# The output projection accumulated beside the SSD mixer, router logits from the raw residual, and one weight load for all token blocks of an expert

### What does this kernel compute?

```python
m_l = _ada(cond_lat, ada_w[i], ada_b[i])            # 6 vectors of 1024, from 1024 x 6144 weights
mix_l = jnp.concatenate([fourier_mixer(pl[0], four_w[i]), s5_l, gla_l, ssd_l], axis=-1)
x_lat = x_lat + m_l[2] * (mix_l @ w_out[i])         # 256 x 1024 @ 1024 x 1024
h_l = _modulate(_rmsnorm(x_lat, norm_ffn_g[i]), m_l[3], m_l[4])
f_l = moe_ffn(h_l.reshape(-1, D_MODEL), ...)
x_lat = x_lat + m_l[5] * f_l
return _rmsnorm(x_lat, final_g)

# in moe_ffn
logits = (h @ router_w + router_b)
top_logit, top_idx = lax.top_k(logits, TOP_K)
gu = xb @ w_gu[e] + b_gu[e]                         # 1024 x 2048 weights of expert e, 8.4 MB
act = (up + 1.0) * gate * jax.nn.sigmoid(SWIGLU_ALPHA * gate)
return act @ w_dn[e] + b_dn[e]                      # 1024 x 1024 weights, 4.2 MB
```

### Which lines change?

- The output projection is taken by row blocks of `w_out` (256 rows, both halves of a mixer's output) and accumulates in PSUM banks 4 to 7. The three blocks of Fourier, S5 and GLA are issued between the products of the SSD states (`sds0` to `sds6`), which then have banks 0 to 3 only; the first block waits until the eight banks used before `sds0` are empty. The block of the SSD mixer comes when its result is ready.
- The router's weights are multiplied by the norm's gain ahead of time (`rwg`), the shift's share of the logits is computed as a row (`cB`), and the logits and the sums of squares are computed from the raw residual in four groups of 32 partitions of one bank. A product with `fold` turns them to token rows; the inverse root (GpSimd, two numbers a token row) is applied there.
- The token rows `h2TM` come from products of `xT` with diagonal tables of the gain, scaled by ScalarE, and the shift is added by GpSimd.
- The loop of loads runs over the experts that have tokens, not over the items: further items of an expert use the weights that lie in the arena. Three lists (rank of an item's expert, active experts, first item of each) come from the routing's tables.
- The first seven blocks of the stream are loaded into the seven slots of the mixers' data, the modulation weights are loaded by rows (4 KB in one piece for 1 KB), `c` and `c_ctx` are turned ahead of the other parameters, and VectorE norms `x` ahead of two exponentials.

```diff
+SLOT_OF = [FR + n if n < NAHEAD else (n - NAHEAD) % FR for n in range(len(STREAM))]
+BEFORE = [[m for m in range(n) if SLOT_OF[m] == SLOT_OF[n]] for n in range(len(STREAM))]
...
+FOUR_FROM = [name for name, _ in BANKED].index("sds0")
...
-                    src = {"ada": ada, "win": win, "wout": wout}[kind]
-                    c0 = WCOL[b] if kind == "win" else 256 * b
-                    sp.dma_start(dst, src[:, :, c0:c0 + 256]).then_inc(done, 16)
+                    if kind == "ada":
+                        dst = adaview(n)
+                        src = ada[:, 2 * (b % 4):2 * (b % 4) + 2, D * (b // 4):D * (b // 4 + 1)]
+                    elif kind == "win":
+                        src = win[:, :, WCOL[b]:WCOL[b] + 256]
+                    else:
+                        dst = adaview(n)
+                        src = wout[:, 2 * b:2 * (b + 1), :]
+                    sp.dma_start(dst, src).then_inc(done, 16)
...
-            n_items = sp.value_load(ids[0:1, NI:NI + 1], min_val=2, max_val=NI - 3)
-            with sp.Fori(1, n_items) as it:
-                e = sp.value_load(ids[0:1, bass.ds(it + 1, 1)], min_val=0, max_val=NE - 1)
+            n_active = sp.value_load(ids[0:1, AT_ACTIVE:AT_ACTIVE + 1], min_val=2, max_val=NE)
+            with sp.Fori(1, n_active) as x:
+                e = sp.value_load(ids[0:1, bass.ds(x + AT_EXPERT, 1)], min_val=0, max_val=NE - 1)
+                first = sp.value_load(ids[0:1, bass.ds(x + AT_FIRST, 1)], min_val=1, max_val=NI - 3)
                 for c in range(0, NSLOT, 2):
                     if c + 1 == KT - 1:
-                        sp.wait_ge(S("gu_full"), it)
+                        sp.wait_ge(S("gu_full"), first)
                     elif c + 1 == NSLOT - 1:
-                        sp.wait_ge(S("d_full"), it)
+                        sp.wait_ge(S("d_full"), first)
                     else:
-                        sp.wait_ge(slot_read, (NSLOT - 2) * (it - 1) + (NSTREAM + c + 2 - (c + 1) // KT))
+                        sp.wait_ge(slot_read, (NSLOT - 2) * (first - 1) + (NSTREAM + c + 2 - (c + 1) // KT))
...
+            pool.wait_ge(S("ms_ready"), 1)
+            pool.tensor_tensor(r2, ms, neghalf[:, 0:1].to_broadcast([P, 2]), ALU.pow).then_inc(S("r2_ready"), 1)
+            for a in range(2):
+                pool.wait_ge(S("z_scaled"), 2 * (a + 1))
+                pool.tensor_tensor(h2TM[:, a, :], h2TM[:, a, :], shB, ALU.add).then_inc(S("h2_ready"), 1)
...
-            ring.wait_emptied(act, "par")
+            ring.wait_emptied(act, "cnd")
...
+            act.wait_ge(S("g2_ready"), 1)
+            for k in range(KT):
+                ins = nc.scalar.activation(diag[:, k, :], ident, ACT.Identity, scale=g2[:, k:k + 1])
+            ins.then_inc(S("diag_ready"), 1)
...
+                act.wait_ge(S("x2_ready"), k + 1)
+                nc.scalar.activation(xsq[:, k, :], xT[:, k, :], ACT.Square).then_inc(S("xsq_ready"), 1)
+            copy_out("lgs", lgs, bank("lgs")[:, 0:NLAT])
+            act.wait_ge(S("r2_ready"), 1)
+            act.wait_ge(S("z_full"), 1)
             for i in range(4):
-                act.wait_ge(S("x2_ready"), 2 * (i + 1))
-                nc.scalar.activation(xsq[:, 2 * i:2 * i + 2, :], xT[:, 2 * i:2 * i + 2, :],
-                                     ACT.Square).then_inc(S("xsq_ready"), 1)
-            root("ss2", mixT[:, 0, :], 1.0 / D)
-            for i in range(4):
-                copy_out(f"h2{i}", h2TM[:, :, 256 * i:256 * (i + 1)], bank(f"h2{i}").rearrange("p (a n) -> p a n", a=2))
+                a, h = divmod(i, 2)
+                nc.scalar.activation(h2TM[:, a, 512 * h:512 * (h + 1)], psum[:, 4 + i, :], ACT.Identity,
+                                     scale=r2[:, a:a + 1]).then_inc(S("z_scaled"), 1)
...
-            exponential(dt_, ldt)
-            link(mul(zr, lre, dt_))
-            link(mul(zi, lim_, dt_))
-            exponential(ex, zr)
             dve.wait_ge(rstd_ready, 1)
             ring.wait_filled(dve, "xraw3")
             for i in range(4):
                                       ALU.mult)
             ins.then_inc(xn_ready, 1)
+            exponential(dt_, ldt)
+            link(mul(zr, lre, dt_))
+            link(mul(zi, lim_, dt_))
+            exponential(ex, zr)
...
+            gain(g2.unsqueeze(2), mod[:, 32:40, 0:1], R_GFFN)
+            dve.sem_inc(S("g2_ready"), 1)
+            dve.wait_ge(S("router_in"), 32)
+            ring.wait_emptied(dve, "fW")
+            link(mul(rwg, rw, g2.unsqueeze(2).to_broadcast([P, KT, NE])), "rwg_ready")
+            ring.wait_filled(dve, "cB")
+            emptied(add(cB, bank("cB")[:, 0:NE], rbias), "cB")
...
-                ring.wait_filled(dve, f"wo{i}")
-                for o in (2 * i, 2 * i + 1):
-                    ins = v.scalar_tensor_tensor(xT[:, o, :], bank(f"wo{i}")[:, NLAT * (o % 2):NLAT * (o % 2) + NLAT],
-                                                 mod[:, 16 + o, 0:1], xT[:, o, :], ALU.mult, ALU.add)
-                    if o % 2 == 0:
-                        link(ins, "x2_ready")
-                emptied(ins, f"wo{i}")
-                dve.sem_inc(S("x2_ready"), 1)
-                counts["x2_ready"] += 1
-            g2 = tiny[:, 60:68].unsqueeze(2)
-            gain(g2, mod[:, 32:40, 0:1], R_GFFN)
-            ring.wait_emptied(dve, "ss2")
-            link(v.reciprocal(mixT[:, 0, :], mixT[:, 0, :]))
-            link(mul(h2T, xT, mixT[:, 0:1, :].to_broadcast([P, KT, NLAT])))
-            for k in range(KT):
-                ins = v.tensor_scalar(h2T[:, k, :], h2T[:, k, :], g2[:, k, :], mod[:, 24 + k, 0:1], ALU.mult, ALU.add)
-            link(ins, "h2T_ready")
+            for o in range(KT):
+                dve.wait_ge(S("wo_full"), o // 2 + 1)
+                v.scalar_tensor_tensor(xT[:, o, :], psum[:, 4 + o // 2, NLAT * (o % 2):NLAT * (o % 2 + 1)],
+                                       mod[:, 16 + o, 0:1], xT[:, o, :], ALU.mult, ALU.add).then_inc(S("x2_ready"), 1)
...
+            lgb = bank("lg")[:, 0:128].rearrange("p (a x) -> p a x", a=2)
+            link(v.tensor_scalar(ms, lgb[:, :, 32], 1.0 / D, EPS, ALU.mult, ALU.add), "ms_ready")
+            dve.wait_ge(S("r2_ready"), 1)
+            for a in range(2):
+                ins = v.scalar_tensor_tensor(lg[:, a, :], lgb[:, a, 0:NE], r2[:, a:a + 1], cB, ALU.mult, ALU.add)
+            emptied(ins, "lg")
...
-                    for k in range(KT // 2):
-                        for o in range(2):
-                            for h in range(2):
-                                q = 32 * (2 * o + h)
-                                kk = KT // 2 * h + k
-                                ins = mm(b[q:q + 32, P * blk:P * (blk + 1)], cond[:, kk, :],
-                                         sview(n)[:, kk, P * o:P * (o + 1)], start=(k == 0),
-                                         stop=(k == KT // 2 - 1), skip_group_check=True)
+                    for a in range(2):
+                        k = 2 * blk + a
+                        for q in range(4):
+                            ins = mm(b[32 * q:32 * (q + 1), 0:256], cond[:, k, :],
+                                     adaview(n)[:, a, 256 * q:256 * (q + 1)], start=(k == 0), stop=(k == KT - 1),
+                                     skip_group_check=True)
...
+            def shift(k):
+                return mod[:, 24 + k, 0:1].to_broadcast([P, P])
+            for i in range(2):
+                b = start(f"shB{i}")
+                for j in range(4):
+                    ins = mm(b[:, P * j:P * (j + 1)], shift(4 * i + j), ident, start=True, stop=True)
+                ring.mark_filled(ins)
+            b = start("cB")
+            for k in range(KT):
+                ins = mm(b[:, 0:NE], shift(k), rw[:, k, :], start=(k == 0), stop=(k == KT - 1))
...
+            def wo_part(b_, o):
+                n = AT[("wout", b_)]
+                for k in (2 * b_, 2 * b_ + 1):
+                    ins = mm(psum[:, 4 + o // 2, NLAT * (o % 2):NLAT * (o % 2 + 1)],
+                             adaview(n)[:, k % 2, P * o:P * (o + 1)], mixT[:, k, :], start=(k == 0 and o % 2 == 0),
+                             stop=(k == KT - 1), skip_group_check=True)
+                return ins
+            def wo_block(b_):
+                wait_slot(AT[("wout", b_)])
+                for o in range(KT):
+                    ins = wo_part(b_, o)
+                ins.then_inc(slot_read, 1)
+            def sds(n):
                 b = start(f"sds{n}")
                 for d in range(2):
                     a, h = chunk_at(n, d)
                     ins = mm(b[:, 256 * d:256 * (d + 1)], BTM[:, a, h, :], xdec[:, a, d, :], start=True, stop=True)
                 ring.mark_filled(ins)
+            ring.wait_emptied(pe, "xt3")
+            for n in range(4):
+                sds(n)
+            for name in ring.names[FOUR_FROM - 8:FOUR_FROM]:
+                ring.wait_emptied(pe, name)
+            ring.wait_emptied(pe, "fW")
+            pe.wait_ge(S("gla_done"), 1)
```

(146 more changed lines are left out.)

96 lines of the change are left out of this document (49 added, 47 removed).

### Where does the old version spend its time?

The page is one execution under the profiler, slowest core; times in us unless marked ns, Lnnn a source line. Parts: engine busy times, 40 slices in busy tenths (PEclk is TensorE's granted clock), DMA queues, the critical chain, the costliest instruction groups (busy, mean ns, idle before and its releaser), DMA issues.

```text
span 1385.6 us, 17011 instructions
## 1 busy us (share of the span) xinstructions
PE 1196.1 (86%) x6898; PEld 544.0 (39%) x6898; DVE 361.8 (26%) x822; ACT 204.3 (15%) x298; POOL 32.1 (2%) x57
## 2 busy tenths in 40 slices
PE   4899814766779999999999999999999999999996
PEld 3557614645653333333333333333333333333333
DVE  4840765482221211121111121111111111211112
ACT  3202222030101111111111111111111111111111
POOL 1211110000000000000000000000000000000000
PEclk9999956677859999999999999999999999999997
DMA  9833596001449999999999999999999999999993
GB/s 334 260 81 102 153 222 214 18 1 31 180 184 384 426 429 429 428 429 428 428 430 428 429 428 429 429 428 428 429 428 429 429 427 429 428 429 429 428 429 134
DMA packets 79149, 465.40 MB, mean 336 GB/s; under 512 B 11460, under 2 KB 51698, under 8 KB 53650
## 3 DMA queue, kind: packets, MB, share of 16 engines
q1 hardware_dynamic: 70080, 458.32, 80.3%
q10 hardware_dynamic: 7410, 3.83, 1.6%
q0 software_dynamic: 1632, 2.87, 1.4%
HBM read 462.67 MB, written 2.33 MB: 336 GB/s over the span
## 4 chain that ended last, share of the span: by engine, by line
DMA 53%; PE 33%; DVE 9%; issue 2%; ACTq 1%; ACT 1%; DVEq 0%; SPq 0%; POOLq 0%; POOL 0%
DMA arena<-in_exp_w_gu_dram 49%; PE psum L1993 13%; PE psum L1578 6%; PE psum L2017 3%; PE psum L1867 2%; PE psum L1509 2%; DVE arena L884 1%; DMA arena<-s_lags 1%; PE psum L1624 1%; DMA arena<-in_ada_w_dram 1%; PE psum L1966 1%; DMA s_outputs<-arena 1%; PE psum L1792 1%; DVE hbuf L884 1%; PE psum L1953 1%
## 5 line engine op out<-in xcount | busy, mean ns | idle before, releaser
L1993 PE MATMUL psum<-arena,small 128*64 128x512 f32 x2112 | 473.6, 598 | 49.3 <-DMA arena<-in_exp_w_gu_dram 49.3
L1993 PEld LDWEIGHTS psum<-arena,small 128*64 128x64 f32 x2112 | 144.3, 137 | 377.1 <-issue 273.3
L2017 PE MATMUL psum<-arena,small 128*64 128x512 f32 x1056 | 233.9, 595 | 0.0
L1474 DVE TENSOR_SCALAR small<-psum 128x512 f32<-128x512 f32 x33 | 22.8, 692 | 475.4 <-PE psum L1993 475.4
L2017 PEld LDWEIGHTS psum<-arena,small 128*64 128x64 f32 x1056 | 72.9, 137 | 142.8 <-issue 142.8
L841 ACT ACTIVATE small<-small 128x512 f32<-128x512 f32 x33 | 20.8, 630 | 522.0 <-DVE small L1474 522.0
L1448 DVE TENSOR_SCALAR small<-psum,ext 128x256 f32<-128x256 f32 x34 | 16.4, 484 | 285.2 <-PE psum L1959 285.2
L1578 PE MATMUL psum<-hbuf,arena 128*128 128x256 f32 (+1 forms) x240 | 77.5, 480 | 2.7 <-PE psum L1578 1.2
L1966 PE MATMUL psum<-small 64*128 64x256 f32 x544 | 77.6, 405 | 1.7 <-DVE small L884 1.7
L1937 PE MATMUL psum<-proj,ext 128*64 128x512 f32 x272 | 65.7, 605 | 1.8 <-DVE ext L1436 1.8
L1966 PEld LDWEIGHTS psum<-small 64*128 64x128 f32 x544 | 47.4, 187 | 36.2 <-issue 29.3
(11 more groups left out here) (331 smaller groups left out, 849.8 us busy)
## 6 DMA issues: line engine op xcount, KB each, us to landing
arena<-in_exp_w_gu_dram SPq DMA_DIRECT2D x132, 2048.0 KB, 24.9
arena<-in_exp_w_dn_dram SPq DMA_DIRECT2D x66, 2048.0 KB, 21.7
arena<-in_ada_w_dram SPq DMA_DIRECT2D x24, 1024.0 KB, 11.0
arena<-in_w_in_dram SPq DMA_DIRECT2D x8, 1024.0 KB, 14.4
arena<-in_w_out_dram SPq DMA_DIRECT2D x4, 1024.0 KB, 13.6
const<-const_dram SPq DMA_DIRECT2D x1, 1966.0 KB, 13.3
proj<-in_ctx_dram SPq DMA_DIRECT2D x2, 512.0 KB, 4.8
proj<-in_x_dram SPq DMA_DIRECT2D x2, 512.0 KB, 6.0
```

Of the source, the lines that this page charges most:

```text
L1993: ins = mm(psum[q, b_, :], hg[:, c % 4, c // 4, :], slot(c)[:, 1024 * h + 512 * b_:1024 * h + 512 * (b_ + 1)], start=False, stop=(c == KT ...
L2017: ins = mm(psum[q, 3, :], aT[:, j % 4, j // 4, :], slot(8 + c)[:, 1024 * a + 512 * h:1024 * a + 512 * (h + 1)], start=(j == 0), stop=(j == ...
```

### How long did it take before?

| | us |
|---|---|
| time, median of 3 (1389.26 to 1389.55) | 1389.28 |
| the profiled execution: its own time / its span | 1387.76 / 1385.6 |
| TensorE busy | 1196.1 (86%) |
| VectorE busy | 361.8 (26%) |
| SSD result in `mixT`, output projection starts | 333.5 |
| first gate and up product of the first item | 412.5 |
| the item loop's first weight load is issued | 417.7 |
| one item while TensorE does not wait (468.06 to 495.13, first product to first product) | 27.07 |
| DMA rate in the loop | 429 GB/s |
| items run by the loop (198 loads of 2.1 MB, six for each) | 33 |
| from the last item's gate and up product to the end of the span | 28 |

### What was predicted before the run?

The prediction took the item loop's start and its weight loads, with TensorE waiting for DMA in every item, to set the end. 1389.3 - 22 (ahead of the loop) - 14 (one load dropped) = 1353 us, range 1336 to 1369 us.

### Did it help?

The kernel now needs 2.2% less time.

| | before | after |
|---|---|---|
| time, median of 4 runs each, us | 1389.41 (1389.26 to 1389.56) | 1358.89 (1356.89 to 1361.17) |
| ratio after / before | | 0.9784, 95% interval 0.9769 to 0.9798 |
| span of the profiled execution | 1385.6 | 1357.4 |
| S5 result back from DRAM, VectorE goes on | 239.4 | 245.3 |
| SSD output starts | 315.2 | 334.5 |

The kernel is 30.5 us faster. The two profiled executions differ by 28.2 us: 11.9 us come from the part ahead of the loop and 16.3 us from the loop. The forecast had 22 and 14.

A forecast was written before the change was run, and what follows sets the result against it.

The forecast's parts named there:

- 22 and 14: Forecast savings: 22 us ahead of the item loop, 14 us in the loop from dropping one expert's weight load.
- the two causes: An earlier start of the item loop, and fewer weight loads in it.
- a pause of DMA of 12 us and 17 us saved: In mid-loop, a doubled expert idles DMA some 12 us and saves 17 us; less near either loop end, so 14 us taken.
- The forecast's own marks for the pause: In the loop: last load lands about 10 us, second item's first pair is free about 20 us, after the last pair.
- hold the SSD output back by 12 us: Three projection blocks of 7.2 us beside SSD end near 327 us; SSD output started at 315.2 us; mixer some 12 us later.
- Logits 15 us behind the last mixer instead of 53 us: After the last mixer: one block (8 us), the logits' last group, fold and hops (about 7 us), where 53 us stood.
- the start of the kernel I count as nought: Start of the kernel: no gain or loss, as VectorE does the same exponentials before the modulation is read.
- 4 us back for the diagonal products and the longer lists: Routing ahead of the loop: diagonal products before the selection and longer lists cost 4 us of the gain.
- 38 - 12 - 0 - 4 = 22 us: Ahead of the loop: gain behind the last mixer, less SSD hold, nothing for the start, less diagonal products and lists.

The follow-up runs named there:

- both repairs in one kernel: The changed kernel with output projection weight loads held until the S5 result is back, and the gates' exponential ahead of token-row scaling: 1344.47 us, ratio 0.9689.

### Why was the prediction right, and where it was not?

The forecast was 1353 us (1336 to 1369), the measured time 1358.89 us. The direction, the two causes and the range held; the sum was 6 us too good, since costs ahead of the item loop were left out or sized too small. One of its terms came out in part by luck.

**The main cause: one expert's weights are loaded once for its two token blocks.** With this merge alone undone the kernel took 1372.1 us, so it gives about 14 of the 30.5 us; the profiled loop was 15.4 us longer. The mechanism was the forecast one: a dropped load of 29.4 us isn't worth 29.4 us, as the next load can't begin before the second block has read its first slots. That the size fits (14 us) is in part luck. For a doubled expert in mid-loop the forecast had a pause of DMA of 12 us and 17 us saved, and it took 14 us because the place wasn't known. There was exactly one, in mid-loop, and the rates by window show a pause of 14.9 us, which leaves 14.5 us. The forecast's own marks for the pause, 10 and 20 us behind the last gate and up pair, make 10 us; in the profile DMA ran dry about 7 us behind that pair (818 us) and the next load was issued 20.6 us behind it (831.6 us). The whole loop got 16.3 us shorter; the 2 us beyond the dropped load aren't explained.

**The second cause: three of four projection blocks beside the SSD mixer.** The forecast said that they start when VectorE has emptied the last bank, and hold the SSD output back by 12 us. VectorE was done at 310.1 us and the first block began at 311.2 us. With the three blocks put back behind SSD the output started 12.9 us earlier, so this term was right; at the end of the mixer the difference was 9.9 us, because the output products ran faster behind the blocks, at a granted clock of 1.00 for 0.76. Put back, they cost 6.9 us of time (9.7 us where the merge was undone too).

**Logits 15 us behind the last mixer instead of 53 us: right.** They took 15.7 us. What stands on the chain in place of three more blocks, the sums of squares, norm, turns and logits is one block with the logits' parts between its products, one copy, one fold and an inverse root of two numbers a token row. With merge and move both undone the kernel still took 6.9 us less than before; this is what the new logits path, the weight loads by rows and the new order of the start give together, with the two costs below paid. No run takes them apart. The three parts add up to 27.7 of the 30.5 us; differences of 3 us are within the scatter of these kernels.

**The step that failed: "the start of the kernel I count as nought".** It was nearly so up to the S5 result (1.6 us late at 212.5 us), but no term stood for what the stream of weights does to the S5 result's way through DRAM. That result goes to DRAM in eight stores of 32 KB and comes back in one load. The stores took 16.5 us on the chain for 8.5 us before, and the load back 2.9 us for 6.3 us: from the start of this wait to VectorE it was 19.6 us for 14.9 us. VectorE went on 6.0 us later, and SSD began 5.8 us later. With the output projection's four weight loads held until that result was back, that way took 12.4 us and the kernel 1352.1 us. So contention with these four loads is shown as the cause of the long wait; it was there before the change too, and smaller. The loads were issued at the same place in the kernel before, but as rows of 1 KB; now they are rows of 4 KB. The DMA rate from 232 to 242 us was 354 GB/s before and 410 GB/s after. The Trainium skill, "DMA: Bandwidth & Descriptors", on arbitration in "Queues, rings and completion order", says that a DMA engine takes turns between queues packet by packet and drains a whole packet before it switches. By that rule larger packets of the bulk loads make the small stores wait longer; the traces agree in direction (7.34 MB of bulk loads between 205 and 260 us are 1,904 packets after the change and 7,280 before), but no run here had the same loads in small rows at the same rate, so that row length is the reason stays open.

**The term mis-sized: 4 us back for the diagonal products and the longer lists.** It was 9.2 us: 6.0 us from logits to gather and 3.2 us from gather to loop. The forecast had seen that the diagonal products delay the selection, but not that the exponential of the gates stands behind them and behind four scalings in ScalarE's order. With the exponential taken first, the gather came 4.3 us earlier and the kernel took 1352.7 us. The other 3.2 us are the bias product of the down projection, at a granted clock of 0.50 (7.19 us for 4.15 us), and that the change costs them isn't shown. With the three blocks put back behind SSD, and the routing unchanged, this product took 4.18 us; with the merge undone as well it took 7.19 us.

Together: 37.3 us less behind the last mixer, less 10.4 us of hold in SSD, 5.8 us of delay ahead of it and 9.2 us behind the logits, is 11.9 us; the forecast had 38 - 12 - 0 - 4 = 22 us. With both repairs in one kernel it took 1344.5 us, 13.9 us less than the change gave against the kernel before on the same chip, more than the 10 us that were missing there. The repairs don't only undo the two costs: holding the loads also removes contention that the kernel before had, and the bias product took 3.9 us in that kernel.

### What carries over to other kernels?

A load that is dropped from a loop bound by loads saves its own duration less the time for which the stream stands still: here 29.4 - 14.9 us, since the buffers come free only when their last user reads them. Work that is moved beside a stage is to be costed by what it holds back there (12.9 us for 20.7 us of blocks), not only by what it takes off the chain. And when bulk loads are made more efficient, look at the small transfers that run beside them on the critical path: eight stores of 32 KB took 8 us longer, the way to DRAM and back 4.7 us longer, and one wait in the bulk queue gave 6 us of time back.

### What did the hardware show that was not expected?

VectorE's small operations got slower while GpSimd added two tensors from SBUF. A product of 128 x 64 numbers, 0.23 us elsewhere, took 1.69 us and ended at 374.1 us, when GpSimd's two additions (369.4 to 374.0 us) ended; in the kernel with the gates' exponential taken first, three operations of 96 x 1 numbers took 2.31 us for 0.54 us, beside additions from 369.6 to 374.3 us. The Trainium skill, "SBUF — State Buffer", in "Who interferes with whom" and "SBUF: two separate sides", says that a VectorE operation with two inputs in SBUF and a GpSimd operation that reads SBUF exclude each other for a whole instruction. By that rule the second one waits and then runs; the traces agree, as the product of gates has both inputs in SBUF and ends only with GpSimd.

The same 16 instructions, the bias product of the down projection, took 7.19 us at a granted clock of 0.50 and 4.03 to 4.18 us where the clock rose within them. How long TensorE had been busy just before doesn't tell the two apart. In the 18 us that end 1.4 us before them it was busy for 8.4 us in the kernel after the change (7.19 us), and for 8.4 us in two kernels with the three blocks behind SSD: the one with the merge took 4.18 us and the one without it 7.19 us, though both give TensorE the same work up to there. What decides it stays open, and a gain of 3 us at such a place in one profile isn't proof of a repair.
